# Two products of constant blocks ahead of each expert unit's wait for its weights in a float32 hierarchical-MoE layer

**Trace summary.** One profiled execution on the slowest core, in us unless ns is written; L12 is line 12 of the kernel. 1 busy time (PEld: TensorE's weight loads), 2 busy tenths in 40 slices (PEclk: granted clock), 3 DMA queues, 4 the chain that ended last, 5 costly groups with the idle time before them and its releaser, 6 DMA issues. The chain is left out here.

```text
span 743.1 us, 7110 instructions
## 1 busy us (share of the span) xinstructions
PE 648.0 (87%) x2480; PEld 322.1 (43%) x2480; DVE 373.3 (50%) x722; ACT 160.1 (22%) x334; POOL 78.9 (11%) x105
## 2 busy tenths in 40 slices
PE   0399999999999999999999999999787999979840
PEld 0364644444455545556644564434233453333310
DVE  4854265998876773246944238632122232311228
ACT  1420111133222223211222230122111121211113
POOL 0003221210111110000000001112111212110010
PEclk9989999999999999999999999999998999998975
DMA  9990726060606051150560176499999999999626
GB/s 320 389 347 0 251 89 227 1 226 1 227 1 213 14 168 59 43 192 28 206 247 29 56 278 277 192 420 419 420 422 419 422 409 396 411 420 421 240 75 270
DMA packets 50115, 171.75 MB, mean 231 GB/s; under 512 B 10016, under 2 KB 10016, under 8 KB 37152
## 3 DMA queue, kind: packets, MB, share of 16 engines
q1 hardware_dynamic: 41808, 154.98, 53.7%
q0 software_dynamic: 5888, 10.52, 3.8%
q10 hardware_dynamic: 2384, 5.80, 2.2%
HBM read 168.13 MB, written 13.63 MB: 245 GB/s over the span
## 5 line engine op out<-in xcount | busy, mean ns | idle before, releaser
L623 PE MATMUL psum<-ring,hT 128*128 128x512 f32 (+1 forms) x576 | 236.0, 563 | 0.0
L623 PEld LDWEIGHTS psum<-ring,hT 128*128 128x128 f32 x576 | 103.1, 191 | 119.5 <-issue 119.2
L885 PE MATMUL psum<-ring,hT 128*64 128x512 f32 (+1 forms) x416 | 126.2, 626 | 17.4 <-issue 17.4
L885 PEld LDWEIGHTS psum<-ring,hT 128*64 128x64 f32 (+1 forms) x416 | 43.1, 150 | 87.5 <-issue 87.2
L1575 DVE TENSOR_SCALAR work<-work 128x256 f32<-128x256 f32 x18 | 5.3, 294 | 137.2 <-PE psum L895 110.4
L911 PE MATMUL psum<-ring,work 128*64 128x512 f32 (+1 forms) x208 | 63.6, 615 | 6.8 <-issue 5.4
L763 PE MATMUL psum<-ring,hT 128*128 128x512 f32 x128 | 55.7, 593 | 0.7 <-ACT hT L986 0.7
L1192 DVE SCALAR_TENSOR_TENSOR rows<-ring,sm,rows 128x512 f32<-128x512 f32 x64 | 50.9, 796 | 2.2 <-DMA rows<-in_b_ada 0.5
L885 PE MATMUL psum<-rows,hT 128*64 128x512 f32 (+1 forms) x96 | 42.4, 594 | 1.8 <-issue 1.8
L1093 ACT ACTIVATE work<-psum 128x256 f32<-128x256 f32 x18 | 6.9, 384 | 167.2 <-PE psum L885 167.2
L1252 DVE TENSOR_TENSOR ropebuf<-psum,cosT 128x512 f32<-128x512 f32 (+1 forms) x24 | 14.7, 614 | 51.1 <-PE psum L623 39.1
(11 more groups left out here) (243 smaller groups left out, 741.9 us busy)
## 6 DMA issues: line engine op xcount, KB each, us to landing
ring<-in_w_gate_exp SPq DMA_DIRECT2D x26, 1024.0 KB, 12.7
ring<-in_w_up_exp SPq DMA_DIRECT2D x26, 1024.0 KB, 20.7
ring<-in_w_down_exp SPq DMA_DIRECT2D x26, 1024.0 KB, 22.5
ring<-in_w_in SPq DMA_DIRECT2D x8, 2048.0 KB, 9.5
ring<-in_w_ada SPq DMA_DIRECT2D x8, 2048.0 KB, 14.4
ring<-in_w_ada SPq DMA_DIRECT2D x8, 1024.0 KB, 14.2
rows<-in_w_gate_exp SPq DMA_DIRECT2D x6, 1024.0 KB, 14.5
rows<-in_w_up_exp SPq DMA_DIRECT2D x6, 1024.0 KB, 21.8
```

The source lines that it names most:

```text
L623: mm = pe.matmul(o[:, 0:width], hT3[:, k, b * P:(b + 1) * P], w[:, k, :], start=(k == 0), stop=(k == KD - 1))
L885: mm = pe.matmul(o[rows, :], XT[u % 2][:, k, rows], both(SLOT_OF[place])[:, k, :, :], start=(k == 0), stop=(k == KD - 1))
```

**Timings so far.**

| | before |
|---|---|
| median of three runs | 745.86 us (745.66 to 746.33) |
| profiled execution, its time | 745.19 us |
| its span | 743.1 us |
| TensorE busy | 648.0 us (87%) |
| VectorE, ScalarE, GpSimd busy | 50%, 22%, 11% |
| HBM read and written | 168.13 MB, 13.63 MB |
| main queue (q1) | 154.98 MB, 53.7% of 16 DMA engines' span |

**Reference program.**

```python
def _hier_moe(h, w_group, b_group, w_expert, b_expert, w_gate_exp, w_up_exp, w_down_exp):
    B, S, D = h.shape
    T = B * S
    t = h.reshape(T, D)
    ...
    weights = g_top * e_top / jnp.sum(e_top, axis=-1, keepdims=True)
    expert_id = g_sel * EXPERTS_PER_GROUP + e_sel
    combine = jnp.einsum('tk,tke->te', weights, jax.nn.one_hot(expert_id, N_EXPERTS, dtype=jnp.float32))
    y = jnp.zeros((T, D), jnp.float32)
    for e in range(N_EXPERTS):
        hid = jax.nn.silu(t @ w_gate_exp[e]) * (t @ w_up_exp[e])
        y = y + combine[:, e:e + 1] * (hid @ w_down_exp[e]).astype(jnp.float32)
    return y.astype(h.dtype).reshape(B, S, D)
```

**Change tried.** From unit 2 on, TensorE now does two matmuls of the 128x128 identity with 512 columns of the constants, into the PSUM bank that the unit's gate and up matmuls write next, and the waits for the unit's weights come behind them. The waits for the turned tokens and for the bank come ahead of both. The unit's first matmul starts the bank anew, so that the two products are overwritten.

```diff
             def gate_up(u):
-                for place in UNITS[u]:
-                    pe.wait_ge(gu_in[SLOT_OF[place]], 32 * (TURN_OF[place] + 1))
                 pe.wait_ge(xt_ev, 2 * u + 2)
                 if u >= 2:
                     pe.wait_ge(hid_ready, u - 1)
                 o = ps[GU_BANK[u % 2]]
+                if u >= FIRST_UNITS:
+                    for _ in range(2):
+                        pe.matmul(o[:, :], ident, cst[:, 0:512], start=True, stop=True)
+                for place in UNITS[u]:
+                    pe.wait_ge(gu_in[SLOT_OF[place]], 32 * (TURN_OF[place] + 1))
                 n = P // len(UNITS[u])
                 for k in range(KD):
```

**Estimate beforehand.** The prediction took the weights' transfers to set the pace, the last landing setting the end. Four pairs, units 8 to 11, at 0.88 us delay a release 3.5 us: 745.86 + 3.5 = 749.4 us, range 747.6 to 750.8.

**Outcome.** New time over old: 1.0055, so slower.

The changed kernel takes 750.06 us (748.94 to 751.36), against 746.33 us for the kernel before, timed beside it. The ratio is 1.0055, with a 95% interval of 1.0043 to 1.0067: slower by 0.55%, about 4.1 us.

The account below looks back on a forecast made before the run.

Parts of the forecast that it names:

- The price of a pair: Per unit, two constant products cost 2 x 0.44 = 0.88 us at full clock; four pairs, units 8 to 11, 3.5 us.
- the loss isn't made good later: Slices from 650 to 687 us already show 420 GB/s, the most in this part, so the 3.5 us stays lost.
- later waits take up the rest: Behind units 8 to 11, unit 12's pair may add up to 0.9 us; later waits absorb the other added time.
- a kept clock: After waits for weights, products may keep the clock up: 7.09 instead of 9.71 us for 32 matmuls; nothing was credited.
- most units find TensorE waiting: In the expert part TensorE mostly waits for weights; where it waits longer than 0.88 us, the pair vanishes.
- The strongest case against: Queue bridges later releases, clock holds at 573.52 us: about 1 us left, some 746.8 us; chances 0.04 faster, 0.11 within 0.2%.

**Why the prediction was right, and where its sum was not.**

The prediction was slower, 749.4 us, with 747.6 to 750.8 us as its range; 750.06 us was measured. The main cause of the loss is the one that it named: the pairs of products in front of units 8 to 11, the stretch in which TensorE has no wait to hide them in and whose matmuls free the weight slots. With the pairs in front of those four units alone the kernel took 748.18 us against 745.38 us before, ratio 1.0043; with the pairs everywhere but there it took 746.09 us, ratio 1.0012; with all of them the ratio is 1.0055. The first part of the path is shown in the trace of the changed kernel: the load that waits for unit 11's gate and up goes 7.0 us later (627.55 instead of 620.54 us), and the transfers fall to 86 GB/s at 626 to 628 us, where the lowest from 584 to 660 us was 287 before. What follows from there to the end went otherwise than predicted.

**The price of a pair was mis-sized by half.** The prediction put it at 0.88 us, from 7.03 us for 16 matmuls of the same shape. Those 16 records are 8 float32 products, two records each; the loop runs over 8 blocks. A pair took 1.72 to 1.9 us from start to start. This load, whose slot unit 11's gate and up release, therefore moved by 7.0 us and not by 3.5.

The Trainium skill, page "Perfetto Trace Analysis", section "Engine Utilization", gives 307.2 G elements per second as the array's peak output and halves it for FP32_LOW_HIGH. One record of this trace, 128 x 512 elements in 0.43 us or 152 G per second, agrees with the halved rate; but a product is two such records, 0.86 us, and so has a quarter of the peak. The trace does not name the mode.

**That the loss isn't made good later was wrong.** The prediction took the 420 GB/s up to 687 us for a sign that the transfers can't catch up. But at 690 to 700 us the kernel before moved only 286 GB/s while its last up load was still landing, and the changed kernel moved 405. Lost in the dry stretch were about 2.4 MB, 5.6 us at 420 GB/s; the last up weights landed 1.0 us later (699.1 instead of 698.1 us). With four products in front of each of units 8 to 11 and none elsewhere, the same load moved by 13.7 us against the kernel before and the last unit's start by 6.9 us, both counted from the same point of the traces. So some 6 to 7 us of delay were swallowed in both kernels. What fits is that the 16 engines are not equally far: before, the last up load landed 9.5 us behind the gate load that was issued 0.44 us ahead of it (698.1 and 688.6 us; 20.6 and 11.5 us from issue to landing), and after, 3.9 us behind it. At 692 to 694 us of the kernel before the DMA share was 0.58, with that up load still under way: the engines were not all kept busy. The one load of weights still to come could not fill them, as it waited for a slot until 694.75 us. By this reading a dry stretch lets the late engines catch up for nothing; that this is the reason was not isolated.

The Trainium skill, page "DMA: Bandwidth & Descriptors", section "Two DMAs through the same engine are not ordered", says that nothing orders DMAs across the 16 engines. The landing times are in keeping with that: two loads of one size, issued 0.44 us apart, ended 9.5 us apart before. Which engine was late is shown by no run.

**That later waits take up the rest held only in part.** The end was to follow from the last landing of weights alone. In the changed kernel TensorE no longer waits for weights at all behind 572.72 us: the ten pairs from there on take some 18 us, more than the 10.5 us of waits that they replace (0.30, 1.81, 4.00, 0.89 and 3.47 us) and the 2.6 us that a kept clock saves at unit 15 (7.09 instead of 9.71 us). Unit 17 starts at 703.01 us, 3.9 us behind its last weights. Two limits then lie close together. With only the last unit's pair left out, that unit starts straight behind the work ahead of it, and the ratio is 1.0038; this suggests that the last pair lies on TensorE's row, but the interval (1.0024 to 1.0053) overlaps that of the changed kernel (1.0043 to 1.0067). With the pairs of the last four units, 14 to 17, left out it is 1.0055 again: unit 17 waits 3.51 us for its weights, until 700.24 us, and runs 8.78 us instead of 7.09. Taking more pairs away turns most of that row into waits for transfers that the pairs of units 8 to 11 had made late, and into a lower clock. In that trace the stretch from the down matmuls at 573 us to the last ones is still 2.6 us shorter than in the changed kernel's; a later start of it and a longer tail, which differ between other traces of this case too, make up for that.

It was also too much to say that most units find TensorE waiting: 7 of the 16 units from unit 2 on did, and units 2, 3, 4, 7 and 12 had no wait either, beside units 8 to 11. Their pairs still cost little, as the kernel with the pairs everywhere but at units 8 to 11 shows with +0.9 us: what the pairs of units 2 to 4 added was taken up by the 5.09 us wait of unit 5, while the transfers ran on at 420 GB/s.

The errors offset each other: a pair of double the price, most of that delay swallowed by the transfers (7.0 us at the release of the slot, 1.0 us at the last landing), and TensorE's own row adding at the end what the last landing no longer shows. That 749.4 us lies so near to 750.06 us is in this part luck. The strongest case against (a transfer queue that bridges the delay, and a clock that is kept at the down matmuls ahead of unit 8) was half true: the transfers did bridge much of it, but the down matmuls at 573 us ran at the lower clock all the same, 6.29 us against 5.34 before.

Still open is how the +3.2 us of the kernel with pairs in front of units 8 to 11 alone divides. Its trace, of its fastest execution, has the last unit's start 1.3 us later than before against the same point of the trace, and then a tail that is 1.4 us longer: from the issue of the last scatter of rows to that of their read-back 4.96 us instead of 3.54. From the last down matmuls to the end it is 32.0 us in some traces of this case and 33.0 to 33.4 us in others, whatever was changed ahead of it.

**What to carry to other kernels.**

Constant products put in front of a wait are free only where that wait, or one soon behind it, takes them up: list the waits unit by unit, and leave out the stretch in which the engine runs long without a gap, above all where its matmuls free the buffers of a transfer queue that is nearly dry. Take the price of a new instruction from a row whose count is checked against the loop that makes it. A queue at full rate in the middle of a kernel may still have room at its end: look at the rate of the last stretch before a delay is carried to the end in full.

**What the runs showed of the hardware beyond that.**

The granted clock after a wait is not a matter of the wait's length alone: 32 matmuls took 7.09 us behind a wait of 3.47 us in the kernel before, 8.68 us behind one of 3.47 us in the kernel with one product in front of units 8 to 11, and 8.78 us behind one of 3.51 us in the kernel without the pairs of units 14 to 17. The granted clock from 700 to 702 us was 1.00, 0.70 and 0.61. And a higher mean clock is no gain by itself: the changed kernel has 0.975 over its span, the kernel before 0.959, and the changed kernel is the slower one.
